# Ends of the selection masks moved to ScalarE, small masks to GpSimd, and the index copies spread over two blocks, in a hybrid attention layer

## The edit

- A mask's last operation, the scaling from 0/1 to -3e38/0, goes from VectorE to ScalarE (`finish_mask`), for blocks 2 to 6 between the v copies and for block 7 ahead of the attention units. A new semaphore `ties_done` counts two steps of each mask on VectorE; the copies of v and a key transpose wait for it in place of `masks_done`.
- The masks of blocks 0 and 1 and the sum of two halves of the identity (`fold`) go from VectorE, where they stood between the fourth mask and the first low parts of the keys, to GpSimd.
- In the index stage ScalarE's copies of the next block's high parts (one after the other between two blocks before) are spread: one half of the queries at the end of a block, the other half and the keys after the next block's first relu. VectorE's low parts and the causal addition come one unit later, and the unit with four passes of the convolution is number 5 of a block and no longer number 1.
- The semaphore between two operations at the start of the search is replaced by the general one.

```diff
--- before.py
+++ after.py
@@ -358,7 +359,7 @@
 
             if i < TWO_BANKS - 2:
                 return 4 if i < 6 else 3
-            return 4 if i >= TWO_BANKS and i % HEADS == 1 else 2
+            return 4 if i >= TWO_BANKS and i % HEADS == 5 else 2
 
         def bank_of(m):
 
@@ -775,7 +776,7 @@
                 if b in (1, 2):
                     pe.wait_ge(conv_mean, 1)
                 elif b == 3:
-                    pe.wait_ge(masks_done, 1)
+                    pe.wait_ge(ties_done, 1)
                 elif b >= 4:
                     pe.wait_ge(kt_lo, (2, 4, 8, 10)[b - 4])
                 for j in range(CT):
@@ -972,7 +973,7 @@
 
                 b, h = divmod(i, HEADS)
                 if i == LARGE0:
-                    pe.wait_ge(fold_made, 1)
+                    pe.wait_ge(small_made, 2)
                 if h == 0:
                     pe.wait_ge(heads_summed, b)
                 pe.wait_ge(ot_added, large(i))
@@ -1165,22 +1166,29 @@
                     if kind == "k" and b == 0:
                         act.wait_ge(conv_done, CT)
                     if kind == "v":
-                        act.wait_ge(masks_done, sum(OFF[j] < (b + 1) * AW for j in SEL))
+                        act.wait_ge(ties_done, 2 * sum(OFF[j] < (b + 1) * AW for j in SEL) - 1)
                     dst = {"q": q_raw, "k": k_raw, "v": v_raw}[kind][:, b, :]
                     src = bank_of(m)
                 act.activation(dst, src, ACT.Copy).then_inc(proj_out, 1)
 
+            def query_high(b, odd):
+                if odd == 0:
+                    act.wait_ge(idx_turned, b + 1)
+                    if b - 2 in SEL:
+                        act.wait_ge(dots_ready, (b - 2 - SEL[0] + 1) * HEADS)
+                q_bank, own = IDX_BANKS.get(b, (4, 5))[0], half_of(odd)
+                if q_bank is not None:
+                    act.activation(qi_hi[own, b % 2, odd::2, :],
+                                   ps[own, q_bank, :].rearrange("p (c s) -> p c s", c=CT), ACT.Copy)
+
+            def key_high(b):
+                k_bank = IDX_BANKS.get(b, (4, 5))[1]
+                act.activation(ki_hl[:, b * P:(b + 1) * P], ps[:, k_bank, 0:P], ACT.Copy).then_inc(idx_hi, 1)
+
             def idx_high(b):
-                act.wait_ge(idx_turned, b + 1)
-                if b - 2 in SEL:
-                    act.wait_ge(dots_ready, (b - 2 - SEL[0] + 1) * HEADS)
-                q_bank, k_bank = IDX_BANKS.get(b, (4, 5))
-                if q_bank is not None:
-                    for odd in range(2):
-                        own = half_of(odd)
-                        act.activation(qi_hi[own, b % 2, odd::2, :],
-                                       ps[own, q_bank, :].rearrange("p (c s) -> p c s", c=CT), ACT.Copy)
-                act.activation(ki_hl[:, b * P:(b + 1) * P], ps[:, k_bank, 0:P], ACT.Copy).then_inc(idx_hi, 1)
+                query_high(b, 0)
+                query_high(b, 1)
+                key_high(b)
 
             def relu_of(i):
                 b, h = unit_idx[i]
@@ -1225,6 +1233,11 @@
                     act.activation(k_hl[own, :, b, odd::2, :],
                                    K_BANK[b][own, :].rearrange("p (g c s) -> p g c s", g=2, s=P), ACT.Copy
                                    ).then_inc(kt_hi, 1)
+
+            def finish_mask(b):
+                act.wait_ge(ties_done, 2 * (b - SEL[0]) + 2)
+                g = mask[:, OFF[b]:OFF[b] + (b + 1) * P]
+                act.activation(g, g, ACT.Copy, scale=BIG, bias=-BIG).then_inc(masks_done, 1)
 
             def v_high(b):
                 if b == 0:
@@ -1259,8 +1272,11 @@
                         splits(19 + h)
                     if (b - SEL[0]) * HEADS + h in (TWO_BANKS - 2, TWO_BANKS - 1):
                         copy_out(IDX_TILES + (b - SEL[0]) * HEADS + h - TWO_BANKS + 2)
+                    if h == 0 and SEL[0] < b < NB - 1:
+                        query_high(b + 1, 1)
+                        key_high(b + 1)
                 if b + 2 < NB:
-                    idx_high(b + 2)
+                    query_high(b + 2, 0)
             for m in range(IDX_TILES + 2, len(tiles) - 2):
                 g = tiles[m][0]
                 if m == len(tiles) - 4:
@@ -1282,6 +1298,8 @@
                     k_high(b)
                 for b in {3: (0,), 5: (1,)}.get(turns, ()):
                     copy_q(b)
+                for b in {1: (2, 3), 3: (4, 5), 5: (6,)}.get(turns, ()):
+                    finish_mask(b)
                 if turns == 5:
                     v_high(1)
 
@@ -1337,6 +1355,7 @@
                 if m == len(tiles) - 2:
                     v_high(0)
                 copy_out(m)
+            finish_mask(NB - 1)
             for i in range(NU + 6):
                 if i in (3, 5, 8, 10, 12, 14):
                     v_high((3, 5, 8, 10, 12, 14).index(i) + 2)
@@ -1579,8 +1598,17 @@
                 rotate_idx(b)
             for s in range(3 * KT, 3 * KT + 2):
                 split_low(s)
+            def make_small_masks():
+
+                pool.wait_ge(counted, 1)
+                link(pool.tensor_copy(mask[:, SCORES:SCORES + P], causal[:]))
+                pool.memset(mask_1[:, 0:P], 0.0)
+                pool.tensor_copy(mask_1[:, P:2 * P], mask[:, SCORES:SCORES + P]).then_inc(small_made, 1)
+
             for c in range(CT):
                 convolve(c, range((3 + c) * KT + (2 if c == 0 else 0), (4 + c) * KT))
+                if c == 0:
+                    make_small_masks()
                 if c >= 2:
                     add_square(c - 1)
             for s in range((3 + CT) * KT, (3 + CT) * KT + 2):
@@ -1656,6 +1684,7 @@
             for n in range(4):
                 split_q(0, n)
             root_conv()
+            pool.tensor_tensor(fold, ident[:, 0:HD], ident[:, HD:P], ALU.add).then_inc(small_made, 1)
             split_v(1)
             for n in range(4):
                 split_q(1, n)
@@ -1913,11 +1942,11 @@
                         dve.wait_ge(score_added, i)
                         dve.scalar_tensor_tensor(s, relu[i % 2][:, 0:n], w, s, ALU.mult, ALU.add
                                                  ).then_inc(score_added, 1)
-                    if b > SEL[0] and h < 2 and b + 1 < NB:
-                        query_low(b + 1, h)
-                        if h == 1:
+                    if b > SEL[0] and h in (1, 2) and b + 1 < NB:
+                        query_low(b + 1, h - 1)
+                        if h == 2:
                             key_low(b + 1)
-                    if b > SEL[0] and h == 3:
+                    if b > SEL[0] and h == 4:
                         add_causal(b - 1)
             add_causal(NB - 1)
 
@@ -1946,9 +1975,7 @@
             dve.wait_ge(counted, 1)
             dve.tensor_scalar(reject, count, float(TOPK), -2.0 ** 31, ALU.is_lt, ALU.mult).then_inc(rejected, 1)
             dve.wait_ge(rejected, 1)
-            dve.tensor_scalar(flip, reject, 31, 0x7FFFFFFF, ALU.arith_shift_right, ALU.bitwise_and
-                              ).then_inc(flipped, 1)
-            dve.wait_ge(flipped, 1)
+            link(dve.tensor_scalar(flip, reject, 31, 0x7FFFFFFF, ALU.arith_shift_right, ALU.bitwise_and))
             dve.scalar_tensor_tensor(thr, reject, 0x40000000, flip, ALU.bitwise_xor, ALU.bitwise_xor
                                      ).then_inc(thr_ready, 1)
             dve.wait_ge(thr_ready, 1)
@@ -1965,6 +1992,8 @@
                 t = thr[:, j:j + 1].bitcast(F32)
 
                 def above():
+                    if j:
+                        dve.wait_ge(ties_done, 2 * j)
                     dve.tensor_scalar(tied[:, 0:n], s, t, None, ALU.is_equal)
                     link(dve.tensor_scalar(g, s, t, 0.0, ALU.is_gt, ALU.add, accum_out=count[:, j:j + 1]))
 
@@ -1973,25 +2002,18 @@
                     link(dve.tensor_tensor_scan(s, tied[:, 0:n], tied[:, 0:n], 0.0, ALU.add, ALU.max))
 
                 def first_tied():
-                    link(dve.scalar_tensor_tensor(tied[:, 0:n], s, need[:, j:j + 1], tied[:, 0:n], ALU.is_le,
-                                                  ALU.mult))
+                    dve.scalar_tensor_tensor(tied[:, 0:n], s, need[:, j:j + 1], tied[:, 0:n], ALU.is_le, ALU.mult
+                                             ).then_inc(ties_done, 1)
+                    dve.wait_ge(ties_done, 2 * j + 1)
 
                 def join():
-                    link(dve.tensor_tensor(g, g, tied[:, 0:n], ALU.add))
-                    dve.tensor_scalar(g, g, -1.0, BIG, ALU.add, ALU.mult).then_inc(masks_done, 1)
+                    dve.tensor_tensor(g, g, tied[:, 0:n], ALU.add).then_inc(ties_done, 1)
 
                 return [above, places, first_tied, join]
 
             for b in SEL[:4]:
                 for step in mask_steps(b):
                     step()
-
-            link(dve.tensor_copy(mask[:, SCORES:SCORES + P], causal[:]))
-            dve.memset(mask_1[:, 0:P], 0.0)
-            link(dve.tensor_copy(mask_1[:, P:2 * P], mask[:, SCORES:SCORES + P]))
```

(11 more changed lines are left out.)

## What the kernel has to compute

```python
proj = x @ w_in[layer]
q, k, v, qi, ki, wi, gate_b, gate_c, h = _split_cols(proj, IN_SPLIT_SIZES)   # rotary on q, k, qi, ki
# attention, per block of 128 queries, topk = 256 of 1024 keys
dots = einsum('bqhd,bsd->bqhs', qi_b, ki32) * (IDX_DIM ** -0.5)
score = einsum('bqh,bqhs->bqs', w_b, relu(dots))                             # 8 index heads
score = where(admissible[None], score, -inf)
_, idx = lax.top_k(score, topk)
logits = einsum('bqhd,bqkhd->bqhk', q_b, k_sel) * (HEAD_DIM ** -0.5)         # only the selected keys
p = softmax(where(valid, logits, -inf)); out = einsum('bqhk,bqkhd->bqhd', p, v_sel)
...
conv_out = _short_conv(h, gate_b, gate_c, conv_w[layer])
mixed = concatenate([_rms_norm(attn_out, g[:512]), _rms_norm(conv_out, g[512:])])
x = _layer_norm(DEEPNORM_ALPHA * x + mixed @ w_out[layer], ln1_g[layer], ln1_b[layer])
gate, up = split(x @ w_gate_up[layer], 2)
ffn = (silu(gate) * up) @ w_down[layer]
x = _layer_norm(DEEPNORM_ALPHA * x + ffn, ln2_g[layer], ln2_b[layer])
```

## Where the time went without the edit

| | |
|---|---|
| time, median of 3 runs | 1259.06 us (1258.22 to 1260.74) |
| the profiled execution: its own time, its span | 1261.54 us, 1259.7 us |
| busy share of the span: TensorE (PE) | 97% |
| VectorE (DVE) | 76% |
| GpSimd (POOL) | 53% |
| ScalarE (ACT) | 41% |
| chain that ended last: TensorE, VectorE | 69%, 25% |
| of it, the counting sweeps on VectorE (L1930) | 13% |
| index units | about 66 to 134 us |
| selection, masks, small constants | 134 to 350 us |
| key parts and the last two masks | 350 to 376 us |

### Its profile

One profiled execution on the slowest core, in us unless ns is written; L12 is line 12 of the kernel. 1 busy time (PEld: TensorE's weight loads), 2 busy tenths in 40 slices (PEclk: granted clock), 3 DMA queues, 4 the chain that ended last, 5 costly groups with the idle time before them and its releaser, 6 DMA issues.

```text
span 1259.7 us, 17033 instructions
## 1 busy us (share of the span) xinstructions
PE 1225.9 (97%) x6037; PEld 1033.1 (82%) x6037; DVE 958.8 (76%) x1547; ACT 520.4 (41%) x911; POOL 662.3 (53%) x546
## 2 busy tenths in 40 slices
PE   8999999999988999999999999999999999999997
PEld 8978788888867899788778888888888888888885
DVE  3668999999997888537867776766776766565897
ACT  4366322321338889513533323333323333553451
POOL 2240567896958641108778666666666630020744
PEclk9999999999989999999999999999999999999999
DMA  5232122220002112424145545544445448966664
GB/s 202 72 85 49 39 51 59 67 68 17 17 17 52 35 26 76 152 72 156 57 127 166 177 141 168 177 142 159 162 135 188 159 155 295 352 192 194 199 188 164
DMA packets 121404, 157.66 MB, mean 125 GB/s; under 512 B 7252, under 2 KB 81256, under 8 KB 119912
## 3 DMA queue, kind: packets, MB, share of 16 engines
q1 hardware_dynamic: 121320, 156.57, 38.7%
HBM read 109.09 MB, written 40.11 MB: 118 GB/s over the span
## 4 chain that ended last, share of the span: by engine, by line
PE 69%; DVE 25%; ACT 2%; issue 2%; DMA 1%; POOL 0%; DVEq 0%; SPq 0%; ACTq 0%; POOLq 0%
PE banks L700 19%; PE banks L701 19%; PE banks L702 19%; DVE mask L1930 13%; PE banks L916 2%; DVE step_lo L2272 2%; PE banks L967 2%; PE banks L862 1%; DVE scores L1914 1%; PE banks L935 1%; PE banks L936 1%; PE banks L884 1%; PE banks L883 1%; DVE small L2357 1%; PE banks L716 1%
## 5 line engine op out<-in xcount | busy, mean ns | idle before, releaser
L1930 DVE TENSOR_SCALAR_CACHE_REDUCE mask<-scores,small 128x384 bf16<-128x384 f32 (+1 forms) x186 | 163.7, 944 | 1.1
L2272 DVE TENSOR_TENSOR step_lo<-step_raw,step_hi 128x1024 fp32r<-128x1024 f32 x77 | 111.0, 1462 | 56.8 <-ACT step_hi L1462 56.1
L1698 POOL TENSOR_TENSOR ring_lo<-sum,ring_hi 128x512 fp32r<-128x512 f32 x88 | 122.1, 1389 | 57.4 <-ACT ring_hi L1397 57.3
L700 PE MATMUL banks<-act_hi,ring_hi 128*128 128x512 f32 x352 | 137.0, 389 | 0.0
L702 PE MATMUL banks<-act_hi,ring_lo 128*128 128x512 f32 x352 | 137.0, 389 | 0.0
L701 PE MATMUL banks<-act_lo,ring_hi 128*128 128x512 f32 x352 | 136.9, 389 | 0.0
L1698 POOL TENSOR_TENSOR ring_lo<-gu_raw,ring_hi 128x512 fp32r<-128x512 f32 x66 | 94.3, 1430 | 73.3 <-ACT ring_hi L1397 73.3
L1462 ACT ACTIVATE step_hi<-step_raw 128x1024 fp32r<-128x1024 f32 x77 | 81.6, 1061 | 111.2 <-DMA step_raw<-in_w_down 56.3
L1397 ACT ACTIVATE ring_hi<-sum 128x512 fp32r<-128x512 f32 x88 | 55.1, 630 | 161.6 <-POOL sum L1709 61.6
L700 PE MATMUL banks<-step_hi 128*128 128x512 f32 x308 | 120.0, 390 | 0.2 <-DVE step_lo L2272 0.2
L702 PE MATMUL banks<-step_hi,step_lo 128*128 128x512 f32 x308 | 119.8, 389 | 0.0
(11 more groups left out here) (270 smaller groups left out, 3130.7 us busy)
## 6 DMA issues: line engine op xcount, KB each, us to landing
gu_raw<-in_w_gate_up SPq DMA_DIRECT2D x44, 512.0 KB, 5.2
step_raw<-h_store SPq DMA_DIRECT2D x77, 256.0 KB, 2.9
wd_raw<-in_w_down SPq DMA_DIRECT2D x11, 1024.0 KB, 5.0
h_store<-hid SPq DMA_DIRECT2D x11, 1024.0 KB, 3.9
step_raw<-wd_store SPq DMA_DIRECT2D x44, 256.0 KB, 3.4
wd_store<-wd_raw SPq DMA_DIRECT2D x11, 768.0 KB, 3.4
h_store<-h_sum SPq DMA_DIRECT2D x11, 768.0 KB, 5.4
step_raw<-in_w_down SPq DMA_DIRECT2D x33, 256.0 KB, 3.3
```

Of the source, the lines that this page charges most:

```text
L700: pe.matmul(dst, a[0], b[0], start=first, stop=False)
L1698: pool.tensor_tensor(ring_lo[:, slot], src, ring_hi[:, slot].bitcast(F32), ALU.subtract).then_inc(ring_low, 1)
L1930: c = dve.tensor_scalar(mask[:, part(b)], scores[:, part(b)], threshold(j), 0.0, ALU.is_ge, ALU.add, accum_out=count[:, j:j + 1])
L2272: dve.tensor_tensor(step_lo[n][:], step_raw[n][:], step_hi[n][:].bitcast(F32), ALU.subtract).then_inc(step_low, 1)
```

## Measured

New time over old: 0.9954, so close to no change.

| | before | after |
|---|---|---|
| time, median | 1259.06 us (1258.22 to 1260.74) | 1253.63 us (1251.73 to 1254.48) |
| ratio of after to before, 95% interval | | 0.9954 (0.994 to 0.9969) |
| the profiled execution: time, span | 1261.54, 1259.7 us | 1254.48, 1252.7 us |
| TensorE, VectorE busy | 1225.9, 958.8 us | 1223.6, 952.3 us |
| share of TensorE, VectorE in the chain that ended last | 69%, 25% | 90%, 4% |

What follows compares the result with a forecast made beforehand. TensorE was taken as the bound, busy 97% of the span, so its standstills count. Terms 4.4 (wait) + 3.0 (low clock) + 0.9 (index copies) = 8.3 us, taken from 1259.06, gave 1250.8 us, range 1247.0 to 1256.0.

Steps and rivals of the forecast that it cites:

- The wait ends, and the low clock behind it with it: At the key transposes of the v projection: TensorE's 4.4 us wait ends, and about 3 us from half speed behind it.
- VectorE saves 5.8 us ahead of the low halves: Behind the selection: mask closings, two small-mask copies and the fold's sum leave VectorE, 5.8 us before the first low half.
- GpSimd and ScalarE have time for the work: In the stretch before the low halves of the keys: both wait for others there and can take VectorE's work; no size.
- The index part gives 0.9 us: In the index stage: scores wait less for ScalarE's copies at block starts; one TensorE wait of 0.9 us is counted.
- Later stages are bound by TensorE, so the gain reaches the end: After the v projection: the whole 8.3 us should reach the end, 1259.06 to 1250.8 us.
- the way to a slower kernel: ScalarE holds later key transposes or index block starts; TensorE stops about 4 us, clock falls: 1263 us; chance of slower 0.06.

## Afterwards

### Why the prediction was right in its direction and range, and too large in its sum

The measured outcome is 1253.63 us beside 1259.06, a gain of 5.4 us; forecast were 1250.8 us, a gain of 8.3, with a range of 1247.0 to 1256.0. The main cause of the gain: TensorE had stood still behind the selection, waiting for the low halves of the keys that VectorE made too late, and had then run at half clock; the change takes enough off VectorE's list that the low halves start at 343.7 us and not at 350.1, the wait of 4.4 us is gone, and by 362 us the same matmul starts 8.0 us earlier than before. Of that, 3.0 us are given back where the attention begins, in both traces of the changed kernel.

- **The wait ends, and the low clock behind it with it (forecast 4.4 + 3.0 = 7.4 us; measured 8.0).** Right. With only the small masks and the fold taken from VectorE the longest wait went from 3.9 to 1.2 us and the kernel took 1257.7 us beside 1260.1; with only the scaling taken the longest wait went to 0.8 us and the kernel took 1254.6 us beside 1260.5. The split was off: at 354 us TensorE is already 6.0 us ahead. Up to there VectorE had set the pace, with six low halves from 350.14 to 354.43 us, and TensorE waited three times for them (3.9, 0.5 and 0.4 us); the low clock between these waits cost nothing more. Only the other 2.0 us are the clock.
- **VectorE saves 5.8 us ahead of the low halves.** Somewhat too small: they start 6.4 us earlier. Alone, the small masks and the fold brought them 2.7 us forward (2.6 forecast) and the scaling 4.0 us (3.2 forecast), since other steps of the masks changed their times as well; what changed them was not tested.
- **GpSimd and ScalarE have time for the work.** Right for GpSimd: TensorE's one wait for its low parts of the weights is 1.0 us before and 0.8 after. For ScalarE it was wrong at one place, the mask of block 7.
- **The index part gives 0.9 us.** Wrong: alone it measured 1259.98 us beside 1260.1, ratio 1.0001 (0.9992 to 1.0011). The first unit of a block waits 2.9 us less for its relu over the stage and the others 3.6 us more, and the wait of TensorE that I had counted as saved grew from 0.9 to 1.5 us (another in the same stage shrank from 1.6 to 1.2).
- **Later stages are bound by TensorE, so the gain reaches the end.** This is the step that failed. I looked at the stages' limits and not at what the change puts at their seam. ScalarE ends the last mask (1.06 us) just ahead of the first exponential; TensorE is then busy for 2.35 of 4 us and no longer for 2.98, its clock goes to 0.50 for 6.8 us, and 3.0 us are lost between 372 and 392 us. With that one operation moved 13 units later the clock stayed at 1.00 in the trace and TensorE was 2.9 us further ahead at 392 us; the kernel took 1251.9 us beside 1260.1, a gain of 8.2 us (5.5 to 9.7), which overlaps that of the change (3.9 to 7.6). I had named ScalarE's masks and a second fall of the clock as the way to a slower kernel, but placed them at the key transposes and the index blocks, and left them out of the sum. From 392 us on the gain does reach the end.

The sum by what was measured: 8.0 at the keys, -3.0 at the attention, 0 for the index part: 5.0 us, beside 5.4 measured. The 0.4 us left are within the spread of the executions.

What stays open is when the clock falls at such a stretch. An operation of the same length, added to the kernel before at the same place, left TensorE as little to do (2.35 of 4 us) and cost 0.8 us, at full clock. The Trainium skill, page "TensorE: Matmul & The Clock Gate", section "Part 1: The HAM clock gate", says that the chip sets the clock from how busy TensorE has lately been, by a monitor that runs freely and does not start with the kernel. The traces agree with the second part at their start: in the kernel before, the first rise of the clock comes at 13.9 us, and with the copy added, the same program up to there, before 9.4 us. They also agree that the same stretch need not have the same effect: with the scaling alone moved, the clock fell at the attention in the trace, while two other executions had a mean clock of 0.999, which hardly leaves room for that fall. So the moment at which the stretch comes has a part in it. Whether the work before it has one too, no run tells.

### What to carry to other kernels

A wait of TensorE is worth more than its length when the clock falls behind it, so read the granted clock of the stretch that follows each wait, and check how far the engine that ends it has to be shortened: here TensorE waited 4.7 us in three pieces, two lists taken off VectorE brought it 2.7 and 4.0 us forward, and only together did they end the waits wholly. When work is moved to an idle engine, look for the one place where that engine is on the path, here the seam of two stages, and put the moved work behind it, not ahead of it: a mask that is needed 56 units later stood in front of unit 0. Copies that are spread over an engine's order are not made fewer: the first unit of a block waited 2.9 us less here, the others 3.6 us more. And before a difference of 1 or 2 us is read from medians of a few executions, compare the start of the same matmul in both traces: here the first rise of the clock alone moved whole executions by up to 2.2 us.

### What the runs showed of the hardware that was not expected

- TensorE's clock fell without a long standstill: after the change the longest single waits at the start of the attention are 0.8 and 0.7 us, TensorE is busy for 2.35 of 4 us, and the level is 0.50 behind it. With the copy added to the kernel before, the same 2.35 of 4 us left it at 1.00, and so did 2.38 of 4 us at the keys with the scaling alone.
- A low clock cost next to nothing while TensorE waited anyway. With the small masks alone moved, the clock was low from 351.5 to 354.9 us and before the change from 351.9 to 358.7 us, and the shorter stretch brought only about 0.5 us (2.7 ahead at 354 us, 3.2 at 362), since up to 354.4 us the kernel before was waiting for VectorE's low halves.
- A stretch of low clock comes and goes between executions of one kernel: from about 628 to 640 us the mean is 0.86 in the kernel before and in the second profile of the change, and 1.00 in the first, at a difference of 1.6 us. In four executions of the kernel with the scaling alone the mean clock of the span was 0.994, 0.996, 0.999 and 0.999, within 0.6 us of time.
- The first rise of the clock comes at different moments too: the same matmuls of 128x328 took 0.47 us up to 13.9 us in the kernel before, and 0.31 us from 9.4 us on with the copy added, which moved all that follows by 2.2 us.
